# Trunk layer on eight cores: the last tile's merge with branch b first, and its projections with norms in halves of 256 tokens

**Trace summary.** One profiled execution on the slowest core, in us unless ns is written; L12 is line 12 of the kernel. 1 busy time (PEld: TensorE's weight loads), 2 busy tenths in 40 slices (PEclk: granted clock), 3 DMA queues, 4 the chain that ended last, 5 costly groups with the idle time before them and its releaser, 6 DMA issues.

```text
span 2614.8 us, 39128 instructions; the slowest of 8 cores (2585.3 to 2614.8 us)
## 1 busy us (share of the span) xinstructions
PE 2444.9 (94%) x13666; PEld 1245.3 (48%) x13666; DVE 1727.9 (66%) x3043; ACT 1551.8 (59%) x2331; POOL 204.0 (8%) x551
## 2 busy tenths in 40 slices
PE   6989999879998999999999999999999999998797
PEld 3544545434445444454445544454444544454343
DVE  4847765647757577575875768665876768664654
ACT  5856765628746377462875748665685648742452
POOL 2110111001110011100100001000010001000010
PEclk9999999999999999999999999999999999999898
DMA  9998777887885767956444554545455554434343
GB/s 184 210 204 189 154 159 136 196 195 161 187 160 159 215 155 202 193 170 201 142 137 130 185 185 141 154 153 169 154 157 147 160 199 136 135 116 167 110 154 120
DMA packets 119709, 430.19 MB, mean 165 GB/s; under 512 B 13280, under 2 KB 13408, under 8 KB 119520
## 3 DMA queue, kind: packets, MB, share of 16 engines
q1 hardware_dynamic: 92304, 332.52, 38.5%
q0 software_dynamic: 27216, 95.17, 23.7%
HBM read 463.55 MB, written 59.24 MB: 200 GB/s over the span
## 4 chain that ended last, share of the span: by engine, by line
PE 79%; DMA 12%; ACT 5%; DVE 2%; issue 1%; POOL 0%; SPq 0%; ACTq 0%; POOLq 0%; DVEq 0%
PE pg L647 67%; PE pg L872 4%; DMA sb_wsl<-w_in 3%; PE pg L686 3%; DMA sb_wsl<-w_dn 2%; DMA sb_wsl<-scr_wb 1%; ACT sb_xbf L942 1%; DMA sb_wsl<-w_up 1%; DMA sb_xbf<-xT 1%; DMA sb_wsl<-scr_win 1%; PE pg L997 1%; PE pg L739 1%; DMA sb_wsl<-scr_wug 1%; PE pg L765 1%; PE pg L770 0%
## 5 line engine op out<-in xcount | busy, mean ns | idle before, releaser
L647 PE MATMUL pg<-sb_xbf,sb_wsl 128*128 128x512 bf16 x6400 | 1456.3, 382 | 84.9 <-DMA sb_wsl<-w_in 34.8
L647 PEld LDWEIGHTS pg<-sb_xbf,sb_wsl 128*128 128x128 bf16 x6400 | 619.4, 98 | 809.4 <-issue 124.7
L647 PE MATMUL pg<-sb_arena,sb_wsl 128*128 128x512 bf16 x1408 | 311.9, 379 | 6.3 <-DMA sb_wsl<-w_dn 6.3
L647 PEld LDWEIGHTS pg<-sb_arena,sb_wsl 128*128 128x128 bf16 x1408 | 136.2, 98 | 168.3 <-issue 11.0
L917 DVE SCALAR_TENSOR_TENSOR sb_t32a<-sb_t32a,pg 128x512 f32<-128x512 f32 x96 | 65.8, 686 | 221.1 <-PE pg L647 220.3
L971 DVE SCALAR_TENSOR_TENSOR sb_t32b<-sb_gs,sb_cst,sb_t32b 128x512 f32<-128x512 f32 x176 | 131.7, 748 | 84.4 <-ACT sb_t32b L969 83.5
L982 DVE TENSOR_TENSOR sb_arena<-pg,sb_t32b 128x512 bf16<-128x512 f32 x176 | 120.7, 687 | 87.5 <-PE pg L647 80.7
L911 ACT ACTIVATE sb_t32a<-pg 128x512 f32<-128x512 f32 x96 | 57.0, 596 | 202.9 <-PE pg L647 177.6
L965 ACT ACTIVATE sb_gs<-pg 128x512 f32<-128x512 f32 x176 | 104.3, 593 | 91.6 <-PE pg L647 90.8
L966 POOL COPY sb_cy<-sb_gs 128x2 f32<-128x2 f32 x176 | 53.8, 306 | 1316.1 <-ACT sb_gs L965 1316.1
L647 PE MATMUL pg<-sb_yb,sb_wsl 128*128 128x512 bf16 x512 | 127.3, 402 | 27.3 <-DMA sb_wsl<-scr_wb 24.2
(11 more groups left out here) (178 smaller groups left out, 3317.1 us busy)
## 6 DMA issues: line engine op xcount, KB each, us to landing
sb_wsl<-scr_win SPq DMA_DIRECT2D x204, 512.0 KB, 4.1
sb_wsl<-scr_wug SPq DMA_DIRECT2D x66, 512.0 KB, 4.1
sb_wsl<-w_up POOLq DMA_DIRECT2D x55, 512.0 KB, 7.0
sb_wsl<-scr_wuv SPq DMA_DIRECT2D x55, 512.0 KB, 3.8
sb_wsl<-w_in POOLq DMA_DIRECT2D x52, 512.0 KB, 13.7
sb_wsl<-scr_wdn SPq DMA_DIRECT2D x40, 512.0 KB, 3.7
scr_win<-sb_wsl SPq DMA_DIRECT2D x32, 512.0 KB, 11.0
sb_resid<-xT SPq DMA_DIRECT2D x32, 512.0 KB, 5.0
```

Source lines behind the costliest of these rows:

```text
L647: last = e.matmul(out, lhsT=slot[:, k * 256 + j * 128:k * 256 + (j + 1) * 128], rhs=rhs3[:, k0 + k, :], start=(k0 + k == 0), stop=(k0 + k ...
```

**Old kernel.**

| what | before |
|---|---|
| median of 3 timed runs (lowest, highest) | 2615.2 us (2609.91, 2616.57) |
| profiled execution: its own time; span of its slowest core | 2616.36 us; 2614.8 us |
| spans of the eight cores | 2585.3 to 2614.8 us |
| TensorE busy, share of the span | 2444.9 us, 94% |
| VectorE; ScalarE busy | 1727.9 us, 66%; 1551.8 us, 59% |

**Reference program.**

```python
h = x @ W_in      # columns: sgu u | sgu v | q | f | i | out-gate | gate A | gate B
A: yA = gelu(u) * (W_s layer_norm(gelu(v)) + b)   # 128-position blocks, 8 groups
B: yB = rmsnorm(hgrn2(silu(q), f, i)) * silu(og)  # 8 heads, 128x128 state, chunks of 64
m = sig(gA) * (yA @ W_A) + sig(gB) * (yB @ W_B)
x = LN(alpha * x + m @ W_o)                        # LN1
ffn = (gelu(causal_dwconv3(x @ W_gate)) * (x @ W_val)) @ W_down
x = LN(alpha * x + ffn + sig(x @ W_pg) * (p @ W_pp))   # LN2
```

**Modification.** Only the last tile is computed differently; the others keep their code paths.

- Merge: all four column pairs of branch b (gate, tanh, `yB @ W_B`) come ahead of all four of branch a.
- Weight slots: loads of the last tile take any of five slots (`win1`, `wo`) or of all eight (gates, merge and all of `b_stage`).
- `W_o` and LN1, and `W_down` and LN2, run for tokens 0 to 255 and then for 256 to 511. The first six gate projections of the mixer are split in the same way. `W_down` goes through its column pairs as 0, 1, 2, 3 and then 2, 3, 0, 1; pairs 0 and 1 are loaded a second time.
- The sums of the two norms over the channel blocks move to TensorE: ScalarE writes a bf16 copy and a bf16 square of each block, and two matmuls per block accumulate them in PSUM.
- The residual's rescaling after LN1 gets a later key, `gs` has seven buffers in place of two, and the output is stored in halves.

The core of the diff:

```diff
+SPLIT_G = 6
+SPLIT_V = 0
+LAST_KEY = 30.0
...
+        WL = Union([WR, WH])
+        WL3 = Union([WR, WH, WB])
+        WL2 = Union([WB, WR, WH])
...
+        def parts(t):
+            return (0, 1) if t == NT - 1 else (None,)
+
+        def span(h):
+            return slice(0, TT) if h is None else slice(h * HT, h * HT + HT)
+
...
+        def xall(t):
+            return XBs[t % 2] if None in parts(t) else XH[0] + XH[1]
...
+        def proj_h(sl, j, rhs3, RB, h):
+            if h is None:
+                return proj(sl, j, rhs3, RB)
+            v = VT(GEN)
+            fw.pe([sl] + RB, [v], lambda e, v=v: mm8(e, v.ap[:, 0:HT], sl.ap, j, rhs3[:, :, span(h)]), HT, 8)
+            return v
+
+        BF_ = Rot([x for hs in HB for x in hs])
+        sums = {}
+
+        def psum_stats(dj, h, i):
+            c = span(h)
+            n = TT if h is None else HT
+            if i == 0:
+                sums[h] = (VT(GEN), VT(GEN))
+            for v, f in zip(sums[h], (AF.Copy, AF.Square)):
+                y, Y = BF_.next()
+                fw.act([rbuf(h, dj)], [Y], lambda e, y=y, f=f: e.activation(out=y[:, 0:n], in_=resid[:, dj, c], func=f), n=n)
+                fw.pe([Y, CONSTB], [v], lambda e, v=v, y=y: e.matmul(
+                    v.ap[:, 0:n], lhsT=onesD[:], rhs=y[:, 0:n], start=(i == 0), stop=(i == KC - 1)), n)
...
+        def ln_fin(eps_col, h=None, last=False):
+            c = span(h)
+            n = TT if h is None else HT
+            AY, AS, RS_, NM = lnb(h)
+            if last:
+                mb, eb = sums.pop(h)
+            else:
...
+            rs, nm = lnt[:, 0, c], lnt[:, 1, c]
+            fw.act([mb], own(LNM, h, 3), lambda e, mb=mb: e.activation(out=nm, in_=mb.ap[:, 0:n], func=AF.Square), n=n)
...
+        def stats(dj, rot, h=None, o=0, last=False):
+            c = span(h)
+            n = TT if h is None else HT
+            AY, AS = lnb(h)[:2]
+            i = (dj - o) % KC
+            if last:
+                psum_stats(dj, h, i)
                 return
-            if dj == 1:
-                fw.dve([R[0], R[1]], [ACCY], lambda e: e.tensor_tensor(out=acc[:, 0, :], in0=resid[:, 0, :], in1=resid[:, 1, :], op=ALU.add))
...
+            WV = WL if t == NT - 1 else WR
+            WM = WL3 if t == NT - 1 else WR
             for cbk in range(4):
-                wv = wload(WR, f"win1_{cbk}", w_in[4 + cbk], SLOT, t)
+                wv = wload(WV, f"win1_{cbk}", w_in[4 + cbk], SLOT, t, (gates["win5_3", t],) if t == NT - 1 else ())
...
+            last = t == NT - 1
+            br = ((6, "wa", w_a, ya, YA), (7, "wb", w_b, yb, YB))
+            FTR = Rot([x for xs in FT for x in xs])
+            t1s = {}
+
+            def branch(dp, gi, wname, wsrc, rhs, RB, temps):
+                wg = wload(WM, f"win{gi}_{dp}", w_in[gi * 4 + dp], SLOT, t, (gates["wdn3_16", t - 1],) if last else ())
+                ths = []
+                for j in range(2):
+                    v = proj(wg, j, xbf, XB)
+                    th, TH = temps.next()
+                    fw.act([v], [TH], lambda e, v=v, th=th: e.activation(out=th, in_=v.ap[:], func=AF.Tanh, scale=0.5), tset="G")
+                    ths.append((th, TH))
+                wm = wload(WM, f"{wname}{dp}", wsrc[dp], SLOT, t)
+                for j in range(2):
+                    th, TH = ths[j]
+                    v = proj(wm, j, rhs, RB)
+                    fw.dve([TH, v], [TH], lambda e, v=v, th=th: e.scalar_tensor_tensor(
+                        out=th, in0=th, scalar=1.0, in1=v.ap[:], op0=ALU.add, op1=ALU.mult), n=560)
+                    dj = dp * 2 + j
+                    if dj not in t1s:
+                        t1s[dj] = (th, TH)
+                    else:
+                        t1, T1 = t1s[dj]
+                        fw.dve([T1, TH], [VN[dj // 2]], lambda e, t1=t1, th=th, dj=dj: e.tensor_tensor(
+                            out=mT[:, dj, :], in0=t1, in1=th, op=ALU.add))
+
+            if last:
+                for dp in range(4):
+                    branch(dp, *br[1], FTR)
+                for dp in range(4):
+                    branch(dp, *br[0], TM_)
+            else:
+                for dp in range(4):
+                    for x in br:
+                        branch(dp, *x, TM_)
...
+            wos = {}
+            for h in parts(t):
+                c = span(h)
+                n = TT if h is None else HT
+                for dp in range(4):
+                    if dp not in wos:
+                        wos[dp] = wload(WR if h is None else WL, f"wo{dp}", w_o[dp], SLOT, t, () if h is None else (gates["wa3", t],))
+                    for j in range(2):
+                        dj = dp * 2 + j
+                        v = proj_h(wos[dp], j, mT, VN, h)
+                        fw.dve([rbuf(h, dj), v], [rbuf(h, dj)], lambda e, dj=dj, v=v, c=c, n=n: e.scalar_tensor_tensor(
+                            out=resid[:, dj, c], in0=resid[:, dj, c], scalar=2.0 * ALPHA, in1=v.ap[:, 0:n], op0=ALU.mult, op1=ALU.add), n=n + 48)
+                        stats(dj, TA_, h, 0, t == NT - 1)
+                ln_fin(2, h, t == NT - 1)
+                for dj in range(KC):
+                    ln_chunk(dj, h)
+                    fw.act([rbuf(h, dj), CST], [XB[dj]] + ([] if h is None else [XH[h][dj]]), lambda e, dj=dj, c=c: e.activation(
+                        out=xbf[:, dj, c], in_=resid[:, dj, c], func=AF.Identity,
+                        bias=cs("ln1b", dj, 1), scale=cs("ln1g", dj, 1)), n=n, ptrs=2)
+            fw.key += 14.0 if t < NT - 1 else LAST_KEY
...
+            WX = WB if t < NT - 1 else WL2
+
+            def proj_s(sl, j, ok):
+                if t < NT - 1 or not ok:
+                    return proj(sl, j, xbf, XB)
+                v = VT(GEN)
+                for h in range(2):
+                    fw.pe([sl] + XH[h], [v], lambda e, v=v, h=h: mm8(e, v.ap[:, span(h)], sl.ap, j, xbf[:, :, span(h)]), HT, 8)
+                return v
...
+                    v = proj_s(sg, fc % 2, fc < SPLIT_G)
...
+            wds = {}
+            for h in parts(t):
+                c = span(h)
+                n = TT if h is None else HT
+                o = 4 if h == 1 else 0
+                for dq in range(4):
+                    dp = (dq + o // 2) % 4
+                    if dq >= 2 or h != 1:
+                        wds[dp] = [(k0, nk, wload(WX, f"wdn{dp}_{k0}", w_dn[dp][:, k0 * 256:(k0 + nk) * 256], nk * 256, t))
+                                   for (k0, nk) in ((0, 8), (8, 8), (16, 6))]
+                    vs = [VT(GEN), VT(GEN)]
+                    for (k0, nk, sl) in wds[dp]:
+                        for j in range(2):
+                            fw.pe([sl] + G[k0:k0 + nk], [vs[j]], lambda e, v=vs[j], sl=sl, j=j, k0=k0, nk=nk, c=c, n=n: mm8(
+                                e, v.ap[:, 0:n], sl.ap, j, arena[:, :, c], k0, nk, FC), n, nk)
                     for j in range(2):
-                        fw.pe([sl] + G[k0:k0 + nk], [vs[j]], lambda e, v=vs[j], sl=sl, j=j, k0=k0, nk=nk: mm8(
-                            e, v.ap[:], sl.ap, j, arena, k0, nk, FC), 512, nk)
-                for j in range(2):
-                    dj = dp * 2 + j
-                    v = vs[j]
-                    fw.dve([R[dj], v], [R[dj]], lambda e, dj=dj, v=v: e.tensor_tensor(
-                        out=resid[:, dj, :], in0=resid[:, dj, :], in1=v.ap[:], op=ALU.add))
-                    stats(dj, TB_)
-            ln_fin(0)
-            for dj in range(KC):
-                ln_chunk(dj)
-                fw.act([R[dj], CST], [R[dj]], lambda e, dj=dj: e.activation(
-                    out=resid[:, dj, :], in_=resid[:, dj, :], func=AF.Identity,
-                    bias=cs("ln2b", dj, 1), scale=cs("ln2g", dj, 1)), ptrs=2)
-                if dj % 2 == 1:
-                    i = dj // 2
-                    out_ops.append(fw.dma("sp", s_o[i], R[2 * i:2 * i + 2], [], lambda e, i=i, t=t: e.dma_start(
-                        out=outT[t, :, i * 1024:(i + 1) * 1024], in_=resid[:, 2 * i:2 * i + 2, :].rearrange("p k t -> p (k t)")), 1 << 19))
+                        dj = dp * 2 + j
+                        v = vs[j]
+                        fw.dve([rbuf(h, dj), v], [rbuf(h, dj)], lambda e, dj=dj, v=v, c=c, n=n: e.tensor_tensor(
+                            out=resid[:, dj, c], in0=resid[:, dj, c], in1=v.ap[:, 0:n], op=ALU.add), n=n)
+                        stats(dj, TB_, h, o, t == NT - 1)
+                ln_fin(0, h, t == NT - 1)
+                for dj in range(KC):
+                    ln_chunk(dj, h)
+                    fw.act([rbuf(h, dj), CST], [rbuf(h, dj)], lambda e, dj=dj, c=c: e.activation(
+                        out=resid[:, dj, c], in_=resid[:, dj, c], func=AF.Identity,
+                        bias=cs("ln2b", dj, 1), scale=cs("ln2g", dj, 1)), n=n, ptrs=2)
+                    if dj % 2 == 1:
+                        i = dj // 2
```

(110 more changed lines are left out.)

**Forecast.** In the last tile TensorE was taken to set the pace until its last product, then VectorE. Savings of 6.5 + 9 + 7 + 3 less 4.5 gave 21 us, so 2594 us, between 2580 and 2609.

**Effect.** Change in run time: -1.1%.

The changed kernel takes 2584.66 us (median; before 2614.88 us), a ratio of 0.9892 with a 95% interval of 0.9868 to 0.9915. That is 30 us less, where 21 were forecast; the time lies inside the stated range.

The account below looks back on a forecast made before the run.

Parts of the forecast that it names:

- The weights: Last tile, TensorE's waits for weights from 2335 us on: more slots let weights land ahead, saving 7 of 9.4 us.
- The clock: Last tile: with fewer pauses the clock, 0.90 and 0.84 of full in two stretches, comes back, saving some 3 us.
- LN1: Last tile's LN1 in halves: TensorE projects the second half while the first is normalised; 9 of 15.8 us waited are saved.
- The tail: LN2 and store after TensorE's chain ends: halves shorten 20.4 us to about 13 to 14 us, 6.5 saved.
- The cost of the sums on TensorE: Last tile's norms: 64 added statistics matmuls of 256 columns at 0.118 us each, 7.6 us, 4.5 of it on the path.
- Half-width matmuls cost nothing: Last tile's other matmuls, split in halves: no added cost, since 256 columns take half the time of 512.
- The strongest way to the other side: At W_down, six more loads of 3.7 us each cost 22 us; time stays at 2615 us (0.12 for within 0.3%).

**Why the prediction was right, and which term it mis-sized.**

The main cause of the 30 us is the merge, where branch b now comes ahead of branch a. All kernels of this study do the same up to the sixth-last matmul that sums branch B's squares, some 445 us ahead of the end. From there until the first matmul of W_o, the kernel before took 261.3 us and the changed one takes 244.9 us: 16.4 of the 29.6 us by which the end became shorter. With the old order of the branches put back alone, this section takes 258.3 us. With the old three weight slots put back and the new order kept, it takes 247.4 us. So the order is worth 13.4 to 13.9 us and the slots 2.5 to 3.0 us, in either combination.

The mechanism is a dependency and not a transfer. Branch a needs the norm of v, which ScalarE and VectorE finish 10 to 12 us after TensorE's last product for v (2355.4 to 2365.0 us before, 2358.8 to 2371.2 us after). With branch b first, TensorE has products that don't need it; the changed kernel's timeline shows it busy through the norm (VectorE's row) until `W_s` starts at 2374 us:

```profile
2362.07 5.34 PE L657 MATMUL pg<-sb_yb,sb_wsl 128*128 128x512 bf16 x24
...
2367.25 3.62 PE L657 MATMUL pg<-sb_xbf,sb_wsl 128*128 128x512 bf16 x16
...
2368.24 2.98 DVE L959 TENSOR_SCALAR sb_vn<-sb_arena,sb_rsv,sb_nmv 128x1024 bf16<-128x1024 f32 x4
...
2370.70 3.62 PE L657 MATMUL pg<-sb_yb,sb_wsl 128*128 128x512 bf16 x15
...
2374.15 0.83 PE L964 MATMUL pg<-sb_wsT,sb_vn 128*128 128x128 bf16 x12
```

Point by point:

- **The weights (the term that was mis-sized, and given to the wrong part).** The prediction read 9.4 us of waits for weights in the merge and let more slots take away 7 of them. The waits were real records, but both long ones go with the norm of v. The first (5.4 us) ended 0.8 us before the norm was done. The second (3.8 us) was for a load that was issued only when products held up by the norm had freed a slot. With many slots and the old order, the weights were there and TensorE stood 10.9 us for the norm instead. The section gave 16.4 us, of which the slots made up 2.5 to 3.0, and 1.3 of these at LN1 of the tile before. The prediction's sum has no term for the order. That the sum came near all the same is in part luck: it had a term at this place, for another reason.
- **The clock (foreseen, and sized low at some 3 us).** In the merge TensorE was busy for 246.4 us before and for 241.4 us now with the same products: the time it lost at the lower clock, 1.2 GHz, after pauses. Between 2350 and 2400 us the granted clock was 0.90 of full before and is 1.00 now. Behind the 5.4 us pause eight matmuls took 3.57 us, where eight of the same form took 1.89 us at the full clock. The 5.0 us are part of the 16.4; the rest is idle time.
- **LN1 (9 us foreseen).** From the first W_o matmul to the first product on LN1's output, 31.0 us became 22.9, 8.1 less with the matmuls for the sums already paid. With W_o and LN1 in one piece it takes 31.2 us. With the sums on VectorE and the halves kept it takes 26.8 us. So the halves alone give 4.2 us, the sums alone nothing, both together 8.1. The halves also need a slot for each of W_o's four pieces: with three slots, 27.3 us.
- **The tail (6.5 us foreseen).** From W_down's last matmul to the end, 19.1 us became 11.2, 7.9 less; an operation of VectorE on half the columns lasts 0.41 us where 0.45 was estimated. With W_down and LN2 in one piece, the tail is 17.4 us.
- **The cost of the sums on TensorE (4.5 us foreseen on the path).** W_down's section got 3.5 us longer. With the sums back on VectorE it is 2.8 us shorter and the tail 1.0 us longer; so at LN2 the move to TensorE costs 1.8 us, and at LN1, where VectorE is the one waited for, it gains 3.9.
- **Half-width matmuls cost nothing (right).** Eight of 256 columns took 0.87 us in the chain, 0.109 us each, and sixteen of 512 took 3.45 us, 0.216 us each. The Trainium skill, page "TensorE: Matmul & The Clock Gate", section "Back-to-back issue gap", gives N/2.4 + 2.5 ns for an isolated matmul of N columns at the full clock, an estimate of 109 ns for 256 columns. These rows agree, though they are streams; the 131 ns that the same section of the Trainium skill gives for a stream at 512 columns does not occur here.
- **The strongest way to the other side did not come about.** It was that six more loads, since half of W_down's weights are loaded twice, hold W_down up. They hold nothing up: that section grew by 3.5 us, 2.8 of which go away with the matmuls for the sums, and no wait for its weights is left.

The forecast of 2594 us came out 9 us too high. The merge gave some 6 us more than the 7 and 3 us set down for weights and clock, the tail 1.4 us more, the mixer 0.7 us, and the sums cost 1 us less; LN1 gave 0.9 us less.

Open: the sums on TensorE for LN1 only, and on VectorE for LN2, would by these sections be 1.8 us better; it was not tried. Nor did a run take back alone the later key of the residual's rescaling, the seven buffers of `gs`, the split gate projections, the eight slots of `b_stage` or the store in halves; what each is worth is not shown.

**What to carry to other kernels.**

A wait that a profile puts down to a weight load may lie in the shadow of a dependency, which holds the engine up anyway or frees the buffers late. Before buying slots, look for what the engine would wait for if the load were already there; here reordering independent work was worth about five times the slots. When a tile has nothing to overlap with, splitting its projection and norm into halves pays, but count the buffers that both halves hold (here, all four pieces of W_o).

**What the runs showed of the hardware.**

- Switching ScalarE's table cost what the load took: in the kernel before 1.28 us, with an operation ending at 2343.78 us, the load at 2343.80 and the next operation at 2345.09.
- VectorE's operations overlap at their ends: on 256 columns each lasts 0.41 to 0.42 us but follows the one before after 0.33 to 0.34 us, on 512 columns 0.68 and 0.60 us. Halving the columns cuts the step to 56%, so two halves cost VectorE 12% more than one piece.
- The last tile's stretch took 416.1 us on each of the eight cores, where it had spread over 3.1 us while TensorE waited for weights; with many slots and the old order of the branches it spread over 0.4 us, with three slots in the merge and the new order over 2.0 us.
